# Twelve modulation pieces summed in the projection, and the mLSTM channels gated there, tile by tile

### What does this kernel compute?

```python
mod_l = jax.nn.silu(c) @ w_ada[layer] + b_ada[layer]          # 1024 x 6144 weights per layer
mod_c = jax.nn.silu(c_ctx) @ w_ada[layer] + b_ada[layer]
...
def project(h):
    qa, ka, va, qk_b, vb, ob, gates = split_cols(h @ w_in, sizes)
    qk_b = jax.nn.silu(centred_conv(qk_b, conv_w, conv_b))    # 3 taps along the tokens
    qb, kb = jnp.split(qk_b, 2, axis=-1)
...
hb_c, hb_l = mlstm_bidirectional(m_c, m_l)
```

### Which lines change?

Twelve pieces, not six, are summed in the projection, two per tile in tiles 0 to 5. VectorE forms the sum for one conditioning vector in a chain of dependent steps; ScalarE forms the eight products for the other, and GpSimd adds them through a ring of four buffers. The mLSTM's lead-in then has three units of four sums and no whole piece. A tile's convolution edges are added when the next tile's channels are there (settle), ScalarE takes the tanh (squash), and VectorE gates in the tile after; the last two tiles are gated in the lead-in. The clearing of y_dram on GpSimd comes after the sums, and the loops over the tiles on ScalarE and VectorE are unrolled.

```diff
-SUMMED = 6
+SUMMED = 12
@@ even_project, GpSimd
-                pool.wait_ge(L.w_in[2], 16)
+                for n in range(SUMMED):
+                    for k in range(1, 8):
+                        pool.wait_ge(product_made, 8 * n + k + 1)
...
+                        pool.tensor_tensor(acc_pool, product[0] if k == 1 else acc_pool, product[k % 4], ALU.add).then_inc(product_added, 1)
@@ even_project, ScalarE
+                def squash(t):
+                    act.wait_ge(z_dve, t + 2)
+                    act.wait_ge(settled, 2 * (t + 1 if t + 1 < NTC else t))
+                    for a, b, scale in ((0, 4, BD ** 0.5), (4, 8, 1.0)):
+                        m = act.activation(th[:, a:b, :], L.zT[:, a:b, t * P:(t + 1) * P], ACT.Tanh, scale=scale)
...
+                def weighed(n, half):
+                    act.wait_ge(slab_in[half], n * 16 + 16)
+                    for k in range(4 * half, 4 * half + 4):
...
+                        act.activation(product[k % 4], slabs[:, k, :], ACT.Copy, scale=L.cs[:, k, 1:2]).then_inc(product_made, 1)
                 def tile(i, h):
+                    if sums and not first:
+                        weighed(n, 0)
                     rows_out(i, h)
                     if not first:
                         q_out(*before)
+                    if sums and not first:
+                        weighed(n, 1)
                     v_out(i, h)
...
                     gate_out(i, h)
+                    if sums:
+                        for half in range(2):
+                            weighed(n if first else n + 1, half)
...
+                    if first:
+                        for half in range(2):
+                            weighed(1, half)
                     if not final:
                         squares(i + 1, h)
+                    if not first and not last:
+                        squash(i * 2 + h - 1)
@@ even_project, VectorE
+                def gate(t):
+                    dve.wait_ge(squashed, t + 1)
+                    z = L.zT[:, :, t * P:(t + 1) * P]
+                    dve.scalar_tensor_tensor(out=z, in0=th, scalar=1.0, in1=z, op0=ALU.add, op1=ALU.mult).then_inc(gated, 1)
-                        for kind in range(2):
-                            by = L.cs[:, k, kind:kind + 1]
...
+                            by = L.cs[:, k, 0:1]
...
-                                dve.wait_ge(*c.but(1))
+                                dve.wait_ge(*c.now())
...
+                    if sums and not first:
+                        summed(n)
+                    if t > 1:
+                        gate(t - 2)
                     rows_out(i, h)
...
                     if sums:
-                        summed(i, h, 1)
+                        summed(n if first else n + 1)
...
+                    if first:
+                        summed(1)
+                    if t not in (0, NTC, NT - 1):
+                        settle(t)
                     if not final:
                         normalise(i + 1, h)
@@ even_mlstm
-        units = [("sums", 0, 4)] + [("whole", q) for q in range(whole, whole + 3)] + [("sums", 4, SUMMED)] + [("whole", q) for q in range(whole + 3, LAST[0])]
+        units = [(4 * n, 4 * n + 4) for n in range(SUMMED // 4)]
...
-                for n in range(6):
-                    load(n)
+                for n, (a, b) in enumerate(units):
+                    sp.dma_start(wa[n], g.sum_dram[:, a:b, :, :].rearrange("p n w c -> p (n w) c")).then_inc(ada_in[n], 16)
                 sp.wait_ge(gd, 6)
...
-                pool.wait_ge(z_out, 8)
-                pool.memset(L.hb[:, 0:3, :], 0.0).then_inc(cleared, 1)
+                pool.wait_ge(z_out, 2)
...
-                for cc in range(2, 8):
-                    gated(cc)
```

More of the change, by code:

```diff
@@ L357, in place_of, with is_tile, has_sums @@
     return first, final, final and h == 1, (i, 0) if h else (i - 1, 1), (i + 1, 0) if h else (i, 1)
+def is_tile(i, h, n):
+    return isinstance(i, int) and i * 2 + h == n
+def has_sums(i, h):
+    return not (isinstance(i, int) and i * 2 + h >= SUMMED // 2)
 def modulation_of(g, layer, i, h, k):
@@ L377, in even_project @@
         S.sq = nc.alloc_sbuf_tensor("sq", [P, QK], F32)
-        S.nrm = nc.alloc_sbuf_tensor("nrm", [P, QK], F32)
+        turning = nc.alloc_sbuf_tensor("turning", [P, 2 * QK], F32)
+        S.nrm = turning[:, 0:QK]
         qkr = S.sq
-        S.ra = nc.alloc_sbuf_tensor("ra", [P, AH + AKV, AD // 2], F32)
-        S.rb = nc.alloc_sbuf_tensor("rb", [P, AH + AKV, AD // 2], F32)
+        S.ra, S.rb = (turning[:, QK + n * QK // 2:QK + (n + 1) * QK // 2].rearrange("p (n d) -> p n d", d=AD // 2) for n in range(2))
+        th = turning[:, 0:8 * P].rearrange("p (a n) -> p a n", n=P)
         vo = nc.alloc_sbuf_tensor("vo", [P, 2 * BW], F32)
@@ L403, in even_project @@
         slabs = L.zT[:, :, T - 512:T]
-        acc = [L.qT[:, kind, T - 512:T] for kind in range(2)]
-        slab_in, slab_used = [s("slab_in0"), s("slab_in1")], [s("slab_used0"), s("slab_used1")]
-        acc_st = s("acc_st")
+        acc, acc_pool = (L.qT[:, n, T - 512:T] for n in range(2))
+        product = [L.qT[:, 2, T - 512:T], L.qT[:, 3, T - 512:T], L.kT[:, T - 512:T],
+                   L.v[:, NT - 512 // AKW:NT, :].rearrange("p t n -> p (t n)")]
+        slab_in = [s("slab_in0"), s("slab_in1")]
+        used_dve = [s("used_dve0"), s("used_dve1")]
+        product_made, product_added = s("product_made"), s("product_added")
+        dve_st, pool_st = s("dve_st"), s("pool_st")
+        FREED = SUMMED // 2
+        settled, squashed, gated = s("settled"), s("squashed"), s("gated")
         c = Count(nc, "ep_dve_step")
@@ L417, in slab_load, with sum_store @@
                 def slab_load(n, half):
+                    if n >= SUMMED:
+                        return
                     if n:
-                        sp.wait_ge(slab_used[half], n)
-                    col = (EARLY + n) * 512
+                        sp.wait_ge(used_dve[half], n)
+                        sp.wait_ge(product_made, 8 * n - 4 + 4 * half)
+                    layer, col = (EARLY + n) // (NCHUNK // 2), (EARLY + n) % (NCHUNK // 2) * 512
                     sp.dma_start(slabs[:, 4 * half:4 * half + 4, :],
[L422 to L426, removed]
+                                 A["w_ada"][layer, half * 512:(half + 1) * 512, col:col + 512].rearrange("(k p) n -> p k n", p=P)).then_inc(slab_in[half], 16)
+                def sum_store(n):
+                    sp.wait_ge(used_dve[1], n + 1)
+                    sp.dma_start(g.sum_dram[:, n, 0, :], acc).then_inc(dve_st, 16)
+                    sp.wait_ge(product_added, 7 * n + 7)
+                    sp.dma_start(g.sum_dram[:, n, 1, :], acc_pool).then_inc(pool_st, 16)
                 for at, (a, b), group in W_COLUMNS[2:]:
@@ L432, in _ @@
                 slab_load(0, 1)
-                x_load(1)
                 for n in range(SUMMED):
[L435 to L441, removed]
+                    slab_load(n + 1, 0)
+                    slab_load(n + 1, 1)
+                    sum_store(n)
+                    if n % 2 == 0:
+                        x_load(n // 2 + 1)
+                for n in range(SUMMED // 2 + 1, NTL):
                     x_load(n)
-                sp.wait_ge(acc_st, 16 * SUMMED)
+                sp.wait_ge(dve_st, 16 * SUMMED)
+                sp.wait_ge(pool_st, 16 * SUMMED)
             @block.gpsimd
@@ L449, in _ @@
                 pool.wait_ge(zeroed, 1)
-                pool.wait_ge(L.w_in[2], 16)
+                for n in range(SUMMED):
+                    for k in range(1, 8):
+                        pool.wait_ge(product_made, 8 * n + k + 1)
+                        if n and k == 1:
+                            pool.wait_ge(pool_st, 16 * n)
+                        if n or k > 1:
+                            pool.wait_ge(product_added, 7 * n + k - 1)
+                        pool.tensor_tensor(acc_pool, product[0] if k == 1 else acc_pool, product[k % 4], ALU.add).then_inc(product_added, 1)
                 rows = g.y_dram.rearrange("(b p) d -> p b d", p=P)
@@ L578, in channels_out @@
                 def channels_out(i, h, halves=(0, 1)):
-                    if h == 0 and not place_of(i, h)[0] and not place_of(i, h)[1]:
-                        act.wait_ge(slab_used[1], i * 2)
+                    if is_tile(i, h, FREED):
+                        for half in range(2):
+                            act.wait_ge(used_dve[half], SUMMED)
                     for half in halves:
@@ L589, in q_out @@
                 def q_out(i, h):
-                    if h == 0 and not place_of(i, h)[0] and not place_of(i, h)[1]:
-                        act.wait_ge(acc_st, i * 32)
+                    if is_tile(i, h, FREED):
+                        act.wait_ge(dve_st, 16 * SUMMED)
+                        act.wait_ge(pool_st, 16 * SUMMED)
                     act.wait_ge(qt_done, i * 2 + h + 2)
@@ L594, in q_out @@
```

(156 more changed lines are left out.)

12 lines of the change are left out of this document (2 added, 10 removed).

### What did one profiled run look like?

The page is one execution under the profiler, slowest core; times in us unless marked ns, Lnnn a source line. Parts: engine busy times, 40 slices in busy tenths (PEclk is TensorE's granted clock), DMA queues, the critical chain, the costliest instruction groups (busy, mean ns, idle before and its releaser), DMA issues. The chain is left out here.

```text
span 3142.9 us, 72871 instructions
## 1 busy us (share of the span) xinstructions
PE 2876.6 (92%) x27771; PEld 1881.7 (60%) x27771; DVE 1481.4 (47%) x4244; ACT 1083.3 (34%) x2480; POOL 693.0 (22%) x929
## 2 busy tenths in 40 slices
PE   7999978899999689999987999899999959998895
PEld 4666657655544357776664555477776537785563
DVE  2666436755554522222224677666665342222223
ACT  1211224466611123333333443455553103332232
POOL 0000005798050033332221010000002013332233
PEclk8999988899999899999998999999999979998898
DMA  9822037432052499999984221200003459999997
GB/s 376 291 77 85 14 121 217 114 109 93 1 183 94 176 373 416 410 416 417 418 336 158 85 83 61 74 1 1 1 1 123 148 223 396 417 417 417 418 416 289
DMA packets 167396, 665.00 MB, mean 212 GB/s; under 512 B 25372, under 2 KB 37928, under 8 KB 117620
## 3 DMA queue, kind: packets, MB, share of 16 engines
q1 hardware_dynamic: 136736, 574.30, 47.1%
q0 software_dynamic: 19456, 56.67, 5.1%
q10 hardware_dynamic: 10964, 30.68, 2.6%
HBM read 581.98 MB, written 86.90 MB: 213 GB/s over the span
## 5 line engine op out<-in xcount | busy, mean ns | idle before, releaser
L2879 PE MATMUL ps_g<-w_ring,work 128*32 128x256 f32 x7328 | 434.7, 384 | 26.6 <-DMA w_ring<-in_w 15.1
L2966 DVE STREAM_TRANSPOSE work<-work 128x256 f32<-128x256 f32 x189 | 123.8, 655 | 660.9 <-PE ps_g L2879 638.1
L2932 ACT COPY work<-ps_y 32x256 f32<-32x256 f32 x760 | 275.8, 363 | 289.7 <-PE ps_y L2894 282.9
L2879 PEld LDWEIGHTS ps_g<-w_ring,work 128*32 128x32 f32 x7328 | 285.6, 111 | 144.9 <-issue 33.5
L2879 PE MATMUL ps_g<-w_early,work 128*32 128x256 f32 x4640 | 283.1, 390 | 30.8 <-DMA w_early<-in_w 19.8
L2004 PE MATMUL of_ps_r<-w_early,cat 128*128 128x512 f32 (+1 forms) x608 | 257.2, 579 | 1.6 <-ACT cat L2086 1.6
L486 PE MATMUL ps_r<-w,hT 128*128 128x512 f32 (+1 forms) x640 | 250.2, 547 | 1.5 <-ACT hT L556 1.5
L2879 PEld LDWEIGHTS ps_g<-w_early,work 128*32 128x32 f32 x4640 | 181.6, 112 | 111.7 <-issue 41.9
L2827 POOL DMA_INDIRECT work<-f_dram,ex_idx x200 | 204.5, 1023 | 171.4 <-POOL ex_idx L2824 170.6
L2894 PE MATMUL ps_y<-w_ring,work 128*32 128x256 f32 x3680 | 228.0, 382 | 3.9 <-ACT work L2932 3.4
L2926 ACT ACTIVATE work<-ps_g 128x128 f32<-128x128 f32 x192 | 53.2, 277 | 514.1 <-PE ps_g L2879 507.6
(11 more groups left out here) (509 smaller groups left out, 4441.0 us busy)
## 6 DMA issues: line engine op xcount, KB each, us to landing
w_ring<-in_w SPq DMA_DIRECT2D x232, 1024.0 KB, 25.3
w_early<-in_w SPq DMA_DIRECT2D x152, 1024.0 KB, 25.2
y_dram<-work ACTq DMA_DIRECT2D x190, 128.0 KB, 5.9
y_dram<-zeros POOLq DMA_DIRECT2D x4, 4608.0 KB, 26.8
ea_slab<-in_w_ada SPq DMA_DIRECT2D x64, 256.0 KB, 2.8
zT<-in_w_ada SPq DMA_DIRECT2D x12, 1024.0 KB, 6.5
f_dram<-mo_f SPq DMA_DIRECT2D x18, 512.0 KB, 2.9
w<-in_e_w_in SPq DMA_DIRECT2D x2, 4096.0 KB, 20.9
```

The lines of the kernel that those rows point to most:

```text
L2879: mm = pe.matmul(ps_h[rows, :], xT[:, k * UNIT:(k + 1) * UNIT], w[:, :, kk * DE + n * P:kk * DE + (n + 1) * P], start=k == 0, stop=k == KD ...
L2932: w = act.copy(y[b * UNIT:(b + 1) * UNIT, n * 256:(n + 1) * 256], ps_y[n * UNIT:(n + 1) * UNIT, :])
L2966: dve.transpose(xT.rearrange("p (k t) -> p k t", k=KD), xs.rearrange("p (r k) -> p k r", k=KD)).then_inc(x_turned, 1)
```

### What were the times without the change?

| what | before |
|---|---|
| median of 3 runs | 3143.65 us |
| lowest run | 3140.86 us |
| profiled execution, its own time | 3144.81 us |
| its span | 3142.9 us |
| TensorE busy | 2876.6 us, 92% of the span |
| VectorE busy | 1481.4 us, 47% |
| ScalarE busy | 1083.3 us, 34% |
| GpSimd busy | 693.0 us, 22% |
| mean granted clock of TensorE | 0.954 of full speed |
| zT<-in_w_ada (the slabs of the sums) | 12 transfers of 1024 KB, 6.5 us each |

### What happened to the run time?

Run time went up by 0.77%.

| what | before | after |
|---|---|---|
| median, us | 3142.26 (4 runs) | 3164.74 (4 runs) |
| ratio, 95% interval | 1 | 1.0077, 1.006 to 1.0095 |
| profiled execution / span, us | 3144.81 / 3142.9 | 3162.64 / 3160.9 |
| VectorE / ScalarE / GpSimd busy, us | 1481.4 / 1083.3 / 693.0 | 1539.9 / 1143.8 / 816.3 |
| mean granted clock | 0.954 | 0.951 |

The kernel became slower by 0.8%, about 24 us. One run of the kernel before took 8241.34 us, far from the other three; it is left out of the ratio, and the median of the other three is 3140.86 us.

The account below looks back on a forecast made before the run. The projection was taken as bound by TensorE, the mLSTM's lead-in by DMA transfers. 3143.65 us minus 24 saved in the lead-in plus 2 for late slabs gave about 3122 us, between 3110 and 3140.

Parts of the forecast that it names:

- the load on VectorE: Projection: 16 multiply-adds of about 0.75 us per tile plus 5 us, about 31 of 38 us, fitting beneath TensorE.
- GpSimd's adds as time on GpSimd alone: Projection: 14 adds per tile at 1.25 us each take 17.5 us of 38 on GpSimd.
- The allowance of 2 us for late slabs in the first tiles: Projection: 2 us charged because slabs come late in the first tiles; the only cost in the sum.
- The way to a slower time that the prediction named: Projection: ScalarE's copies and modulation behind GpSimd-paced products, VectorE behind slabs; 90 us lost, about 3210 us; slower by over 2%: 0.04.
- The other half of what it named: Projection: VectorE held behind slabs, part of the same case of 15 us delay per tile over six tiles.
- the lead-in: mLSTM lead-in, bound by transfers: without six whole pieces and most gating, scores at about 475, 24 us saved.
- The gate chain: mLSTM lead-in: what remains there; reaches the row store at 461.5 instead of 464.31 us.
- from there to the first scores: mLSTM lead-in: store, broadcast load and staging after the gate chain, estimated at 13 us.

### Why was the prediction wrong?

The main cause of the slower time: GpSimd's adds and VectorE's multiply-adds both read two operands from SBUF, and beside one another they hold each other up. The multiply-add of 128x512 went from a mean of 745 to 1352 ns, the 84 of them from 56.6 to 113.5 us of VectorE's time, and the projection, bound by TensorE before, grew by 44.1 us because TensorE then waited for VectorE. With the adds cut to one column the step took 752 ns and 36.1 of the 44.1 us were gone. With each add replaced by two clears, which only write, it took 752 ns too, and 35.6 us were gone. No run parts the reading from the adding.

The step that failed is the load on VectorE. The prediction kept the multiply-adds at 0.75 us each, as in a kernel where GpSimd did nothing in that stage, added 5 us for gating and edges, and concluded that about 31 of 38 us "fits beneath TensorE". It priced GpSimd's adds as time on GpSimd alone. Their real price was on VectorE: 113.5 - 56.6 = 56.9 us over six tiles, over 9 us a tile. With the adds cut to one column the 84 steps took 63.2 us, so the new dependent chain accounts for about 6.6 us of that and the adds for the other 50.3.

From the first transposes of one tile to those of the next, VectorE's whole load shows as follows, in a tile before the change and then in one after it (length of the stretch, busy us of TensorE, its weight loads, VectorE, ScalarE and GpSimd, then TensorE's granted clock, DMA share, GB/s):

```profile
100.41:140.39 39.98, 39.98 (x206) 27.78 (x205) 26.49 (x71) 7.92 (x18) 1.83 (x1) 1.00 0.90 323
```

```profile
163.15:210.16 47.01, 43.04 (x205) 29.26 (x206) 36.76 (x73) 19.08 (x36) 20.68 (x14) 0.94 0.41 134
```

In the five such stretches from 60 to 303 us after the change VectorE was busy for 36.8 to 39.5 us, where 31 were forecast, and a tile that TensorE works through without a gap takes 39.98 us. (Two of the 16 multiply-adds that the prediction counted per tile are plain multiplications of 0.48 us; that changes little.)

A second step was missing: which of VectorE's results TensorE waits for first. The sum of loads asks whether a tile's work fits in a tile's time; but the copy of k stands behind a whole piece's sum, and TensorE's next transposes need the buffer that it empties: in the kernel before they start at 100.41 us, 7 us after the transposes of q and k at 93.43 have filled it. That one wait took 32.2 us in five times, 16.3 us the longest. The rest of the 44.1 us isn't wait but slower work: from 62 us to the start of the lead-in the same 1985 matmuls kept TensorE busy for 380.15 us before and 391.66 us after, with a granted clock of 1.00 and 0.95.

```profile
62.00:447.41 385.41, 380.15 (x1985) 266.67 (x1983) 214.04 (x606) 73.39 (x168) 7.55 (x4) 1.00 0.32 114
```

```profile
62.00:491.46 429.46, 391.66 (x1985) 272.82 (x1983) 283.46 (x642) 143.09 (x280) 130.76 (x88) 0.95 0.41 138
```

Between 99 and 137 us, where the longest wait lies, the mean granted clock is 0.78 of the full 2.4 GHz, and sixteen matmuls behind the wait take 8.31 us instead of 7.03. With the copies put ahead of the sums the wait for k was down to 0.6 us, but with the steps still at 1335 ns other waits took its place, and the kernel took 3145.48 us, the same as before the change (ratio 1.0006, 0.9996 to 1.0015). So the order decided where the slow steps were felt, and the slow steps that they were felt at all.

The allowance of 2 us for late slabs in the first tiles was too small as well: with GpSimd's adds cut to one column, the projection was still 7.9 us longer than before the change, nearly all of it one wait of 6.1 us for the copy of k in the second tile. VectorE sums three pieces ahead of that copy, and in doing so it waited 2.8 us for a slab and 4.2 us for the store of the sum before. What each of these is worth wasn't tried.

The way to a slower time that the prediction named, ScalarE's copies held up behind products that GpSimd paces, isn't what happened. With VectorE's multiply-adds cut to one column, and the products paced by whole adds as before, TensorE waited 3.8 us in all. The other half of what it named, VectorE held up behind slabs, was small: in the changed kernel it waited 2.1 us for a slab and 4.1 us for a store.

What held: the lead-in. 24 us were forecast to be saved, and it fell from 51.5 to 29.7 us, by 21.8. The gate chain reached its first store 14.4 us after the start where 14.1 were forecast; from there to the first scores 15.3 us went by instead of 13. So the sum had the gain nearly right and the cost at a twentieth of its size.

Behind the first scores the changed kernel was 4.3 us shorter in the profiled executions (2639.77 against 2644.04 us). No run was made for that, and its cause is open.

The Trainium skill, "SBUF — State Buffer", section "Who interferes with whom", says that a VectorE instruction with two inputs in SBUF contends with a GpSimd instruction that reads SBUF and not with one that only writes it. The runs here agree: 1352 ns beside adds, 752 ns beside clears that kept GpSimd busy for 89.1 us.

### What carries over to other kernels?

An idle engine's time wasn't free here, as the work put there reads SBUF while VectorE runs operations with two SBUF operands. In such a case, price the work on both engines, at the duration of a row in which the two did overlap. Then check each result that the busiest engine waits for against its place in the other engine's order, not only whether the loads fit. When a reorder brings the time back only in part, look whether the cost is still there and has just moved to another wait.

### What did the runs show of the hardware?

Beside one another, a multiply-add of VectorE and an add of GpSimd, both 128x512 in f32, came in step: the adds began 1.68 and 1.67 us apart.

```profile
107.07 1.54 POOL L479 TENSOR_TENSOR qT<-qT,kT 128x512 f32<-128x512 f32 x1
...
108.75 1.53 POOL L479 TENSOR_TENSOR qT<-qT,v 128x512 f32<-128x512 f32 x1
...
109.39 3.11 DVE L775 SCALAR_TENSOR_TENSOR qT<-zT,cs,qT 128x512 f32<-128x512 f32 x2 [0.23 <-DVE qT L775]
...
110.42 1.53 POOL L479 TENSOR_TENSOR qT<-qT 128x512 f32<-128x512 f32 x1
```

Alone they take 0.75 and 1.27 us, 2.02 us together. The Trainium skill, "SBUF — State Buffer", section "Summary: rules for kernel authors", says of such a pair that the one to issue second is fully blocked until the first has finished. By the measured 1.67 us for a pair, the whole durations don't exclude each other here; about 0.35 us of them overlaps, and the two together gain little over running in turn.

A shorter operation of VectorE with two SBUF operands was held up too. In the run with the copies moved ahead of the sums, a multiplication of 128x320 took 1.44 us beside an add, against 0.49 us without one:

```profile
123.57 1.34 POOL L479 TENSOR_TENSOR qT<-qT 128x512 f32<-128x512 f32 x1 [6.33 <-DMA sum_dram<-qT]
123.83 1.44 DVE L329 TENSOR_TENSOR turning<-turning,rope_sb 128x320 f32<-128x320 f32 x1
```

VectorE's convolution steps, which read one tensor from PSUM and one from SBUF, were not: in the changed kernel four of them took 1.12 us beside an add of 1.28 us, and their mean, 343 ns, is that of the kernel before.

```profile
137.74 1.28 POOL L479 TENSOR_TENSOR qT<-qT,kT 128x512 f32<-128x512 f32 x1
137.91 1.12 DVE L743 SCALAR_TENSOR_TENSOR zT<-ps_ab,halfw,zT 128x127 f32<-128x127 f32 x4
```

With each add replaced by two clears the multiply-adds were left alone, but not every operation of VectorE. The plain multiplication of 128x512, the first step of a piece, took 0.84 or 0.85 us in four of twelve cases, each with a clear beside it, against 0.47 to 0.49 us in the others:

```profile
138.47 0.85 DVE L775 TENSOR_SCALAR qT<-zT,cs 128x512 f32<-128x512 f32 x1
138.52 0.53 POOL L480 MEMSET qT<- 128x512 f32 x1 [10.85 <-ACT qT L646]
```
